# A hybrid decoder step on 8 cores: four small moves around TensorE's waits in the projection stages

### Which function is being tuned?

```python
def project(h, pos, norm_g, w_in, qnorm_g, w_uq, w_uk, kvnorm_g):
    z = rms_norm(h, norm_g) @ w_in
    rq, rk, rv, cq, ckv, kpe, mq, gate = _split_cols(z, IN_SIZES)
    rq = rope(rq.reshape(B, T, RET_HEADS, HEAD_DIM), pos)
    rk = rope(rk.reshape(B, T, RET_HEADS, HEAD_DIM), pos) * (HEAD_DIM ** -0.5)
    q = jnp.einsum('btc,chd->bthd', rms_norm(cq, qnorm_g), w_uq)
    ...
def mem_kv(mem, mem_norm_g, w_mem_kv):
    kv = rms_norm(mem, mem_norm_g) @ w_mem_kv
```

### What does the change do?

In the first weight tile, the cast and the subtraction are each done in two halves of four column groups, and TensorE starts on the first half. The two diagonals for the memory row are made by ScalarE in place of DVE. DVE scales the sample's sums at step 0, ahead of the rotation of block 0's keys. TensorE waits for the last sine products ahead of the second query product, not the first.

```diff
@@ ScalarE, own_projection
             if k == 2:
-                high(0)
+                act.wait_ge(w.raw_in[0], 16)
+                for half in range(2):
+                    cols = slice(half * KD // 2 * P, (half + 1) * KD // 2 * P)
+                    last = act.copy(wh[0][:, :, :].rearrange("p k c -> p (k c)")[:, cols], raw[0][:, cols]).then_inc((half_hi_ok, w.hi)[half], 1)
...
+            if i == STATS_AT + 1:
+                act.wait_ge(mn_ok, 1)
+                act.wait_ge(rot_ok, HEADS)
+                for n in range(2):
+                    last = act.activation(w.part[:, n * P:(n + 1) * P], keep.ident[:, :], ACT.Copy, scale=m.mem_root[:, n:n + 1])
+                last.then_inc(row_diag_ok, 1)
@@ VectorE, own_projection
             if k == 2:
-                low(0)
+                for half in range(2):
+                    cols = slice(half * KD // 2 * P, (half + 1) * KD // 2 * P)
+                    dve.wait_ge((half_hi_ok, w.hi)[half], 1)
+                    dve.tensor_tensor(wl[0][:, :, :].rearrange("p k c -> p (k c)")[:, cols], raw[0][:, cols],
+                                      wh[0][:, :, :].rearrange("p k c -> p (k c)")[:, cols], ALU.subtract).then_inc((half_lo_ok, w.lo)[half], 1)
...
-            if i == STATS_AT + 1:
-                dve.wait_ge(mn_ok, 1)
-                dve.wait_ge(rot_ok, HEADS)
-                for n in range(2):
-                    last = dve.tensor_scalar(w.part[:, n * P:(n + 1) * P], keep.ident[:, :], m.mem_root[:, n:n + 1], None, ALU.mult)
-                last.then_inc(row_diag_ok, 1)
@@ TensorE, up_query and the tiles of own_projection
             if o == 0:
                 pe.wait_ge(z_norm_ok, 1)
                 pe.wait_ge(uq_in, 16 * 2)
+            if o == 1:
                 pe.wait_ge(sin_ok, HEADS)
...
-            pe.wait_ge(w.lo, i + 1)
+            if i:
+                pe.wait_ge(w.lo, i + 1)
+            else:
+                pe.wait_ge(half_lo_ok, 1)
...
+                if i == 0 and k == KD // 2:
+                    pe.wait_ge(w.lo, 1)
@@ VectorE, keys_and_pages
         for n in range(END):
             s, p = divmod(n, 3)
-            sample(n)
+            if n != 1:
+                sample(max(n, 1))
```

More of the change, by code:

```diff
@@ L236, in own_projection @@
         "mem_mean_ok op_chain mem_chain sw_ps sin_ok cos_ok row_diag_ok row_ps gained_ok")
-    sq_sum_ok, = signals.all("sq_sum_ok")
+    sq_sum_ok, half_hi_ok, half_lo_ok = signals.all("sq_sum_ok half_hi_ok half_lo_ok")
     uq_in, uq_ok, pe_sw_ps, pe_sin_ok, pe_rot_ok, ql_ps, clear_ok = signals.all(
```

### Where does the old version spend its time?

How to read it: one execution, slowest core, us unless ns; L and a number is a source line. 1 busy time by engine, 2 the same in 40 slices (tenths; PEclk the granted TensorE clock), 3 DMA queues, 4 the chain that set the end, 5 groups by cost and what they waited for, 6 DMA issues and landing times. The chain is left out here.

```text
span 655.0 us, 12216 instructions; the slowest of 8 cores (643.3 to 655.0 us)
## 1 busy us (share of the span) xinstructions
PE 612.6 (94%) x4979; PEld 493.4 (75%) x4979; DVE 329.0 (50%) x673; ACT 210.5 (32%) x413; POOL 165.7 (25%) x197
## 2 busy tenths in 40 slices
PE   2999989998999999999999999999967999998994
PEld 2998979677878787888788778788854576767882
DVE  3655559916545265545455465435325223431595
ACT  5336445323323222331333123323111232424332
POOL 1048120214044144241444242413110031001101
PEclk9999989998999899999999999999977999999997
DMA  7899937783355253345553433350058940015301
GB/s 213 259 293 293 281 97 223 196 230 114 96 165 178 93 165 97 116 154 177 164 172 100 159 115 127 131 176 21 23 150 230 305 161 0 1 33 176 113 1 65
DMA packets 40770, 96.03 MB, mean 147 GB/s; under 512 B 6918, under 2 KB 23048, under 8 KB 38154
## 3 DMA queue, kind: packets, MB, share of 16 engines
q1 hardware_dynamic: 37130, 74.27, 37.9%
q0 software_dynamic: 3584, 20.97, 9.8%
HBM read 85.25 MB, written 9.98 MB: 145 GB/s over the span
## 5 line engine op out<-in xcount | busy, mean ns | idle before, releaser
L191 PE MATMUL first_ps<-kv_high,first_xh 128*128 128x512 f32 (+1 forms) x192 | 73.3, 382 | 0.0
L191 PE MATMUL first_ps<-kv_high,kv_xh 128*128 128x512 f32 (+1 forms) x192 | 73.2, 381 | 0.0
L192 PE MATMUL first_ps<-kv_low,first_xh 128*128 128x512 f32 (+1 forms) x192 | 71.0, 370 | 0.0
L193 PE MATMUL first_ps<-kv_high,first_xl 128*128 128x512 f32 (+1 forms) x192 | 70.9, 370 | 0.0
L192 PE MATMUL first_ps<-kv_low,kv_xh 128*128 128x512 f32 (+1 forms) x192 | 70.9, 369 | 0.0
L193 PE MATMUL first_ps<-kv_high,kv_xl 128*128 128x512 f32 (+1 forms) x192 | 70.9, 369 | 0.0
L191 PE MATMUL first_ps<-op_xh,op_wh 128*128 128x258 f32 x184 | 56.4, 307 | 12.2 <-DVE op_wl L403 12.1
L193 PE MATMUL first_ps<-op_xh,op_wl 128*128 128x258 f32 x184 | 53.0, 288 | 0.0
L192 PE MATMUL first_ps<-op_xl,op_wh 128*128 128x258 f32 x184 | 53.0, 288 | 0.0
L403 DVE TENSOR_TENSOR op_wl<-raw,op_wh 128x1024 fp32r<-128x1024 f32 x23 | 28.7, 1247 | 34.3 <-ACT op_wh L330 34.2
L191 PEld LDWEIGHTS first_ps<-op_xh,op_wh 128*128 128x128 f32 x184 | 35.9, 195 | 12.8 <-issue 12.1
(11 more groups left out here) (348 smaller groups left out, 1269.5 us busy)
## 6 DMA issues: line engine op xcount, KB each, us to landing
raw<-w_tiles SPq DMA_DIRECT2D x23, 512.0 KB, 5.7
first_rows<-x_rows SPq DMA_DIRECT2D x16, 512.0 KB
mg_w_rest<-w_out SPq DMA_DIRECT2D x9, 512.0 KB, 7.7
first_xr<-x_t SPq DMA_DIRECT2D x8, 512.0 KB, 6.0
kv_xr<-x_t SPq DMA_DIRECT2D x8, 512.0 KB, 5.5
late<-s_keys SPq DMA_DIRECT2D x8, 384.0 KB, 8.4
kv_rot<-rot_all SPq DMA_DIRECT2D x16, 144.0 KB, 3.9
mid_w_mem_keys<-w_mem SPq DMA_DIRECT2D x4, 512.0 KB, 7.0
```

Of the source, the lines that this page charges most:

```text
L191: pe.matmul(out, high_w, high_x, start=start, stop=False)
L192: pe.matmul(out, high_w, low_x, start=False, stop=False)
L193: return pe.matmul(out, low_w, high_x, start=False, stop=stop)
```

### How long did it take before?

| | us |
|---|---|
| time before, median of 3 runs (lowest, highest) | 655.64 (654.45, 678.39) |
| the profiled execution: its time | 656.83 |
| its span, slowest core (core 7) | 655.0 |
| spans of cores 0 to 3 | 644.3, 648.0, 643.3, 646.8 |
| spans of cores 4 to 7 | 652.0, 653.3, 653.0, 655.0 |
| TensorE (PE) busy | 612.6 (94%) |
| VectorE (DVE), ScalarE (ACT), GpSimd (POOL) busy | 329.0, 210.5, 165.7 |
| DVE's subtraction for one weight tile (L403), mean of 23 | 1.247 |
| DMA busy share, 100 to 124 us and 124 to 146 us | 0.73, 0.82 |
| TensorE's wait for the sample's sums: core 5, core 6 | 0.6, none |

### What was predicted before the run?

TensorE, busy 94% of the span, bounds the kernel. Terms 1.1 + 2.9 + 0.9 + 0.9 = 5.8 us on every core, 2.6 us more on core 7; slowest core about 6 us earlier: 649.6 us, between 646.0 and 653.5.

### What happened to the run time?

New time over old: 0.9906, so faster.

The change makes the kernel 0.94% faster: the ratio is 0.9906, with a 95% interval of 0.9889 to 0.9924, or about 6.2 us. The ratio leaves out executions in which one die was disturbed. The others took 647.48 and 648.49 us, beside 653.5 to 655.64 us before. The profiled execution took 647.48 us, its slowest core (core 4) 645.7 us; before, core 7 took 655.0 us.

A forecast was written before the change was run, and what follows sets the result against it.

The forecast's parts named there:

- The diagonals: Memory row's product: nearly all of TensorE's 2.9 us wait goes, and about 0.9 us on the six query products behind it.
- The first tile by halves: First weight tile: with cast and subtraction in halves, TensorE's first product starts 1.1 us earlier, on every core.
- The sine's wait one product later: Query's first product: TensorE stops waiting 0.9 us there for the last sine, on every core.
- The sample's sums ahead of the rotation: Sums behind the rotation on DVE: 2.6 us of TensorE's wait won on core 7 alone, little on the next slowest cores.
- Passed on to the end: TensorE-bound stages after the edits pass the early gains on; slowest core ends about 6 us earlier, near 649.6 us.
- The prediction's warning: If transfers set the stretch at 100 to 146 us, gains end waiting for block 1's rows; kernel 657 us; slower: 0.02.

### Why the time came out near the forecast, and which terms were mis-sized

**Main cause.** The kernel became about 6.2 us faster (ratio 0.9906, interval 0.9889 to 0.9924), above all because TensorE no longer waits 2.9 us for two small diagonal matrices. DVE needed 3.78 us for them because each of its two operations was held for a whole GpSimd operation of 1.9 us. With the diagonals left on DVE and GpSimd's multiplication held until they were done, they took 0.48 us (ScalarE takes 0.69 us), the wait was gone, and the ratio was 0.9936 (0.9909 to 0.9963): the gain came from ending the collision, not from a faster engine. With the diagonals moved to ScalarE as the only edit, the mean span of the eight cores fell by 4.0 us (647.8 to 643.8 us). With all edits but this one the ratio was 0.9959 (0.9939 to 0.9978).

The Trainium skill, SBUF — State Buffer, section "Who interferes with whom", says that DVE and GpSimd share a pair of ports that one instruction holds to its end while the other is blocked, and that `tensor_scalar` is among the operations that can want it. The trace agrees: 1.92 and 1.94 us for operations that take 0.28 us each with GpSimd held, and one GpSimd operation of 1.90 or 1.91 us beside each.

**The diagonals, forecast 2.9 us of wait and 0.9 us of slower products behind it on every core: 3.9 us, by two misses that cancel.** From the memory mean's product to the first query-latent product TensorE needed 18.7 us before and 14.8 us after in the mean, 3.9 us less, and the six query products went from 2.41 us (core 7) to 1.47 us (core 4). The granted clock goes with the latter: before, it was at 0.50, the 1.2 GHz level, while TensorE worked behind its 2.9 us of idleness; after, it stayed at 1.00, the 2.4 GHz level. TensorE's windows on core 7 before (window us, length, busy, clock, DMA share, GB/s):

```profile
84.00:86.00 2.00, 0.22 (x1) 0.82 0.09 35
86.00:88.00 2.00, 2.00 (x7) 0.50 0.29 23
```

on core 2 of the same execution, behind the same wait of 2.93 us:

```profile
84.00:86.00 2.00, 0.14 (x1) 1.00 0.09 37
86.00:88.00 2.00, 2.00 (x13) 1.00 0.08 6
```

and on core 4 after:

```profile
80.00:84.00 4.00, 4.00 (x30) 1.00 0.48 157
```

So the slower products are not a loss on every core: on core 2 the clock stayed at 1.00, the six products took 1.47 us, and the stretch took 17.1 us. Over the eight cores the clock cost 1.6 us in the mean (18.7 against 17.1 us), more than the 0.9 us forecast, because the products around the six were slow too (the memory row's own four took 1.22 us on core 7 and 0.71 us on core 2). Not foreseen was that the collision moved on: a subtraction on DVE now takes 2.54 instead of 1.23 us beside GpSimd, and the memory row's copy behind it makes TensorE wait 0.6 us. The sum is 2.9 + 1.6 - 0.6 = 3.9 us; that it comes so near to the forecast 3.8 us is luck.

**The first tile by halves, forecast 1.1 us: 0.97 us.** From the cast's start to the first product took 2.39 us before (core 7) and 1.42 us after (core 4).

**The sine's wait one product later, forecast 0.9 us: 1.0 to 1.3 us** by the mean stretch from the first sine product to the first query product, 17.7 to 17.9 us with the wait in front and 16.6 to 16.7 us with it one product later. Neither this edit nor the first tile's was run alone, so what each is worth at the end is not shown.

**The sample's sums ahead of the rotation: this term was set too small, as far as the intervals go.** The prediction gave it 2.6 us on one core and little on the others, so that the slowest core would gain little from it. Moved alone, the sums gave a ratio of 0.9961 (0.9927 to 0.9996), 0.3 to 4.8 us on the slowest core; the medians differ by 1.5 us, and the mean span of the eight cores fell by 1.3 us. The wait is not a property of core 7. It falls on other cores in other executions (2.0 us on cores 0 and 7 in one, 1.2 us on cores 0 and 5 in another, with the diagonals alone moved), and in these two and the kernel before, the slowest core was one that had it. Part of it is the same collision: DVE's multiplication of 128x2 elements for the sums lasted 0.96 to 1.03 us beside a GpSimd operation on every core of the kernel before, and 0.16 us on six cores of the changed kernel. With the sums left back in the otherwise changed kernel, the ratio was 0.9940 (0.9909 to 0.9970), against 0.9906.

**Passed on to the end: forecast for all of the 5.8 us that every core was to gain.** The mean of the cores bears this out for the largest term, and the slowest core leaves it open. With the diagonals alone moved, 3.9 us were won in the stretch and the mean span of the eight cores fell by 4.0 us; the slowest core gained some 2.5 us (ratio 0.9962, interval 0.9936 to 0.9987, which still contains 3.9 us). On the slowest core of the profiled execution TensorE then waited 1.24 us for the sums, and its clock was at its lower level behind that. With all four edits no core waits there, and the gain reached the end: TensorE began the sums 6.9 us earlier in the mean of 8 cores (142.1 to 135.2 us; 0.6 us of this is the first tile's data, which landed earlier), and began attention 7.7 us earlier (489.0 to 481.3 us), in one execution of each kernel. The prediction's warning, that the stretch from 100 to 146 us might be set by transfers and the gain end in a wait for block 1's rows, did not come true: no core waits for the sums or for block 0's keys there.

**From the terms to the forecast.** The forecast of about 6 us does not follow from the terms. By them, core 7 of the profiled execution would have ended 8.4 us earlier, at 646.6 us, and core 5, the next, 5.8 us earlier, at 647.5 us: 7.5 us for the slowest core. The measured 6.2 us is near the forecast partly by luck.

Taken out of the changed kernel, the diagonals' edit costs most: the ratio goes from 0.9906 to 0.9959, some 3.5 us, with intervals that do not overlap (0.9889 to 0.9924 and 0.9939 to 0.9978). Taking out the sums' edit costs some 2.2 us (0.9940), with intervals that do. What stays open is the exact split of the 6.2 us between these two on the slowest core: alone, their intervals (0.9936 to 0.9987 and 0.9927 to 0.9996) cover each other. In the mean span of the eight cores the diagonals alone won 4.0 us and the sums alone 1.3 us.

### What carries over to other kernels?

When a small DVE operation lasts as long as the GpSimd operation beside it, look at GpSimd's program first: letting GpSimd wait (0.66 us here) may do as much as moving the work to another engine, and here it left the next DVE operation less held too (1.52 against 2.54 us). When the time is that of the slowest of several cores, look for a wait on every core and over several executions before pricing it; a wait that only one core shows in one profile may move from core to core and still set the time.

### What did the runs show of the hardware?

TensorE's clock also fell where its records show no idle time. On core 4 of the changed kernel, the 24 products of one column each for the sample's sums run from 135.8 us on, and then the clock is at 0.50, the 1.2 GHz level, with TensorE busy throughout (window us, length, busy, clock, DMA share, GB/s):

```profile
136.00:138.00 2.00, 2.00 (x21) 1.00 1.00 353
138.00:140.00 2.00, 2.00 (x10) 0.50 0.84 333
140.00:142.00 2.00, 2.00 (x8) 0.65 0.30 57
```

On core 0 of the same execution, behind the same products, it stayed at full:

```profile
136.00:138.00 2.00, 2.00 (x16) 1.00 1.06 418
138.00:140.00 2.00, 2.00 (x10) 1.00 0.55 129
140.00:142.00 2.00, 2.00 (x10) 1.00 0.85 264
```

The stretch from the sums to the first turned keys took 15.4 us on core 4 and 13.9 us on core 0 (135.8 to 151.2 and 134.4 to 148.3 us). What decided between the two cores is not shown. On cores without a wait for the sums, the stretch takes close to one of these two values in every run (13.8 to 14.2 or 15.3 to 15.6 us). This explains part of why it differs from core to core and hardly tells the edits apart in its mean: one core of eight stayed at full clock in the changed kernel and five with the sums left back, whose mean is 14.7 us against 15.2 us in spite of its three small waits.
